# A two-layer hybrid decoder step on eight cores: a fourth PSUM bank for two MLPs, another order of table work, and other places in the queues for three transfers

**Profile.** One profiled execution on the slowest core, in us unless ns is written; L12 is line 12 of the kernel. 1 busy time (PEld: TensorE's weight loads), 2 busy tenths in 40 slices (PEclk: granted clock), 3 DMA queues, 4 the chain that ended last, 5 costly groups with the idle time before them and its releaser, 6 DMA issues.

```text
span 2279.3 us, 34987 instructions; the slowest of 8 cores (2265.8 to 2279.3 us)
## 1 busy us (share of the span) xinstructions
PE 1817.6 (80%) x10596; PEld 925.5 (41%) x10596; DVE 1319.1 (58%) x3121; ACT 976.8 (43%) x1883; POOL 476.9 (21%) x709
## 2 busy tenths in 40 slices
PE   5525888569887987877797878978798889888997
PEld 1222434225565654332254545334344344343343
DVE  7754655435655653556575475756555564656654
ACT  3325344225556543413355355434354455345422
POOL 2230021311222121223310221113122311222110
PEclk9757899779999998888999989999999999999999
DMA  7239546667775655577788557958677767766586
GB/s 155 63 53 186 96 83 102 137 143 127 124 114 93 112 108 88 90 165 182 163 168 198 89 98 153 182 108 141 116 129 129 114 105 133 121 116 107 122 148 120
DMA packets 161461, 283.85 MB, mean 125 GB/s; under 512 B 44144, under 2 KB 99568, under 8 KB 159728
## 3 DMA queue, kind: packets, MB, share of 16 engines
q0 software_dynamic: 59328, 211.84, 56.6%
q1 hardware_dynamic: 101952, 69.78, 10.8%
HBM read 461.08 MB, written 31.72 MB: 216 GB/s over the span
## 4 chain that ended last, share of the span: by engine, by line
PE 47%; DVE 19%; ACT 14%; issue 11%; DMA 6%; SPq 2%; DVEq 1%; ACTq 0%; POOL 0%; POOLq 0%
PE ps L642 13%; PE ps L655 12%; PE ps L2318 7%; PE ps L1828 4%; ACT arena L694 2%; PE ps L2330 2%; PE ps L1498 2%; PE ps L1882 2%; DVE arena L747 2%; DVE arena L795 2%; ACT L711 1%; DMA ret_s<-arena 1%; DMA arena<-wo 1%; DMA y_scr<-arena 1%; DVE arena L1249 1%
## 5 line engine op out<-in xcount | busy, mean ns | idle before, releaser
L642 PE MATMUL ps<-arena 128*128 128x512 bf16 (+1 forms) x3520 | 730.8, 360 | 79.5 <-DVE arena L747 47.1
L642 PEld LDWEIGHTS ps<-arena 128*128 128x128 bf16 x3520 | 342.3, 102 | 386.8 <-issue 149.1
L655 PE MATMUL ps<-arena 128*128 128x512 bf16 (+1 forms) x1760 | 339.7, 348 | 25.0 <-DVE arena L747 19.8
L694 ACT ACTIVATE arena<-ps,consts_sb 128x512 f32<-128x512 f32 (+1 forms) x220 | 157.4, 715 | 405.2 <-PE ps L642 266.9
L655 PEld LDWEIGHTS ps<-arena 128*128 128x128 bf16 x1760 | 170.0, 99 | 170.5 <-issue 42.5
L2318 PE MATMUL ps<-arena 128*128 128x512 bf16 (+1 forms) x960 | 196.3, 356 | 52.7 <-DVE arena L2411 16.1
L747 DVE TENSOR_TENSOR arena<-arena,ps 128x512 bf16<-128x512 f32 (+1 forms) x220 | 127.0, 590 | 168.1 <-ACT arena L711 129.9
L565 POOL DMA_DIRECT2D arena<-wgu x176 | 96.5, 549 | 526.6 <-PE ps L642 315.8
L758 DVE TENSOR_TENSOR x<-x,ps 128x512 f32<-128x512 f32 (+1 forms) x160 | 93.9, 592 | 166.6 <-PE ps L655 166.3
L795 DVE SCALAR_TENSOR_TENSOR arena<-ps,consts_sb,arena 128x511 f32<-128x511 f32 x132 | 98.6, 747 | 133.4 <-ACT arena L694 132.9
L2318 PEld LDWEIGHTS ps<-arena 128*128 128x128 bf16 x960 | 94.3, 101 | 145.3 <-issue 72.9
(11 more groups left out here) (249 smaller groups left out, 2547.1 us busy)
## 6 DMA issues: line engine op xcount, KB each, us to landing
arena<-wgu POOLq DMA_DIRECT2D x176, 512.0 KB, 6.6
arena<-wd POOLq DMA_DIRECT2D x80, 512.0 KB, 6.3
arena<-wc POOLq DMA_DIRECT2D x64, 512.0 KB, 6.1
arena<-wab POOLq DMA_DIRECT2D x40, 512.0 KB, 8.3
arena<-wo POOLq DMA_DIRECT2D x32, 512.0 KB, 7.7
x<-xp SPq DMA_DIRECT2D x8, 1024.0 KB, 13.1
arena<-hg SPq DMA_DIRECT2D x32, 256.0 KB, 6.8
hg_s<-arena SPq DMA_DIRECT2D x32, 256.0 KB, 6.3
```

Of the source, the lines that this page charges most:

```text
L642: ins = mm(bank(K, use)[:, 0:n], lhsT=w[:, 0 if kind == "G" else 1, k, :], rhs=F.hF[:, k, c0:c0 + n], start=k == 0, stop=k == KT - 1)
L655: ins = mm(bank(K, use)[:, 0:n], lhsT=w, rhs=F.actT[:, j, c0:c0 + n], start=j == 0, stop=j == FH - 1)
L694: nc.scalar.activation(out=cb[:, c0:c0 + n], in_=b[:, 0:n], func=AF.Identity, bias=K.consts[:, cbo + f:cbo + f + 1], scale=K.consts[:, cw2 ...
```

**Timings so far.**

| | us |
|---|---|
| median of three timed executions | 2362.38 (2284.12 to 2421.32) |
| profiled execution, its own time | 2280.85 |
| span of its slowest core (the cores: 2265.8 to 2279.3) | 2279.3 |
| TensorE busy (share of the span) | 1817.6 (80%) |
| VectorE busy | 1319.1 (58%) |
| ScalarE busy | 976.8 (43%) |
| GpSimd busy | 476.9 (21%) |
| mean granted TensorE clock, by core | 0.914 to 0.918 |

**Computes.**

```python
def _trunk(x, pos, s5_re, s5_im, ret, hg, conv, p):     # on the prompt (8 x 2048) and on the samples (128 x 4)
    for layer in range(2):
        h = _rmsnorm(x, p['norm_mix'][layer])
        y = _ab_mixer(h, ...) if layer == 0 else _hgrn_mixer(h, ...)
        x = x + y
        h = _rmsnorm(x, p['norm_ffn'][layer])
        x = x + _conv_ffn(h, conv[layer], ...)
    return _rmsnorm(x, p['norm_final'])

def _ab_mixer(h, ...):                                   # layer 0
    u, q, k, v, g = split(h @ w_in)                      # 512 columns each
    y_s5, s_re, s_im = _s5(u, ...)                       # 32 groups of 16 channels, 64 complex states each
    q, k = _rotary(q, pos), _rotary(k, pos) * RET_DK ** -0.5
    o, ret_new = _retention(q, k, v, ret0)               # 4 heads of 128, chunks of 128 tokens
    o = o * rsqrt(mean(o * o) + eps)
    return concat([y_s5, silu(g) * o]) @ w_out, s_re, s_im, ret_new

def _s5(u, ...):
    y = Re(C s) + D * u                                  # s: the scan of the complex states
    y = gelu(y)
    return y * sigmoid(y @ glu_w + glu_b)

def _conv_ffn(h, buf, w_gate, w_up, conv_w, conv_b, w_down):   # 1024 -> 2816 -> 1024
    gpre = h @ w_gate
    conv = conv_b + causal_depthwise_conv_3(concat([buf, gpre]))
    return (silu(conv) * (h @ w_up)) @ w_down
```

**Modification.** It does five things. In the steps of the layer 0 mixers of segments 2 and 3, bank P1 goes from the mixer to the MLP beside it, and the mixer's products that had it take X, P0 or Y. In the first step the output tables (`ye`) are built one place earlier, the `tab` products come ahead of the fourth scan step, and the retention tiles 1 and 2 are finished later. The load of the last output weights of the first step is put ahead of the first MLP loads in GpSimd's queue. In segment 1 SyncE issues y's read between the samples' units instead of ahead of them, and `s5y` comes after two units, not three. New retention states have three places in SBUF, not two.

```diff
--- before.py
+++ after.py
@@ -247,7 +247,7 @@
     p += [(("sy", 2), 5), (("ytr", NT - 1), 1), (("last",), 0), (("sy", 3), 5)]
     if s == SMP:
         ru = [(("ru", i), 1) for i in range(NSS)]
-        p += [(("s5s",), 6)] + ru[0:3] + [(("s5y",), 4)] + ru[3:] + [(("rend",), 8), (("ytr", NT), 4)]
+        p += [(("s5s",), 6)] + ru[0:2] + [(("s5y",), 4)] + ru[2:] + [(("rend",), 8), (("ytr", NT), 4)]
     else:
         p += [(("wait",), 16)]
     p += [(("glu", b), 6) for b in range(2 if s == SMP else 1)]
@@ -259,9 +259,9 @@
     def step(t):
         return [("sv", t), ("sb", t)]
 
-    p = [("col0",), ("vg", 0), ("sc", 0)] + step(0) + [("vg", 1), ("o", 0), ("kv", 0), ("sc", 1), ("yt", 0)] + step(1) + [("ye", 0), ("ytr", 0)]
-    p += [("vg", 2), ("o", 1), ("kv", 1)] + step(2) + [("ye", 1), ("yt", 1), ("vg", 3)] + step(3) + [("tab",), ("sc", 2), ("o", 2), ("kv", 2), ("ytr", 1)]
-    p += [("sy", 0), ("sy", 1), ("yt", 2), ("sy", 2), ("last",), ("sy", 3), ("sc", 3), ("ytr", 2)]
+    p = [("col0",), ("vg", 0), ("sc", 0)] + step(0) + [("vg", 1), ("o", 0), ("kv", 0), ("sc", 1), ("yt", 0), ("ye", 0)] + step(1) + [("ytr", 0), ("ye", 1)]
+    p += [("vg", 2), ("o", 1), ("kv", 1)] + step(2) + [("tab",), ("yt", 1), ("vg", 3)] + step(3) + [("sc", 2)]
+    p += [("sy", 0), ("sy", 1), ("ytr", 1), ("sy", 2), ("last",), ("sy", 3), ("o", 2), ("kv", 2), ("sc", 3), ("yt", 2), ("ytr", 2)]
     return p + [("o", 3), ("kv", 3), ("yt", 3), ("ytr", 3), ("wait",), ("glu", 0)]
 
 
@@ -381,6 +381,7 @@
 
 
 FB = (0, 1, 2)
+FOUR = ((1, 1), (2, 0))
 P0, P1, X, Y, Z = 3, 4, 5, 6, 7
 
 
@@ -404,15 +405,18 @@
     if x[0] == "F":
         _, s, l, (kind, *a) = x
         name = {"G": gate(s), "U": "fu", "D": "fd", "ss": "fss"}.get(kind)
+        fb = FB + (P1,) if (s, l) in FOUR else FB
         if name:
             for ci in parts(s):
-                out.append(((name, s, l, *a, ci), FB[n["F"] % 3]))
+                out.append(((name, s, l, *a, ci), fb[n["F"] % len(fb)]))
                 n["F"] += 1
         return out
     _, stage, s, (kind, *a) = x
 
+    second = X if stage == "ab" and s >= 2 else P1
+
     def p(use):
-        out.append((use, (P0, P1)[n["P"] % 2]))
+        out.append((use, (P0, second)[n["P"] % 2]))
         n["P"] += 1
 
     if kind in ("xss",):
@@ -427,7 +431,7 @@
     elif kind == "tab":
         out += [(("it", "k", q, g2), (X, Y)[g2]) for q in range(4) for g2 in range(2)]
     elif kind == "vg":
-        out += [(("v", s, a[0]), P0), (("g", s, a[0]), P1)]
+        out += [(("v", s, a[0]), P0), (("g", s, a[0]), second)]
     elif kind == "sc" and stage == "ab":
         out += [(("asc", s, a[0]), Y), (("ktr", s, a[0]), P0)]
     elif kind == "o" and stage == "ab":
@@ -439,7 +443,7 @@
     elif kind == "sv":
         out += [(("sv", s, a[0]), Y)]
     elif kind == "sy":
-        out += [(("sy", s, a[0], 0), X), (("sy", s, a[0], 1), P1)]
+        out += [(("sy", s, a[0], 0), X), (("sy", s, a[0], 1), P1 if s < 2 else P0)]
     elif kind == "s5s":
         out += [(("s5v",), X)]
     elif kind == "s5y":
@@ -451,10 +455,10 @@
     elif kind == "rend":
         out += [(("rtr", s, NT), Y)]
     elif kind == "glu":
-        out += [(("glu", s, a[0], mo), (P0, P1, X, Z)[mo]) for mo in range(4)]
+        out += [(("glu", s, a[0], mo), (P0, P1 if s < 2 else Y, X, Z)[mo]) for mo in range(4)]
     elif kind == "out":
         for ci in parts(s):
-            out.append((("out", stage, s, a[0], ci), (P0, P1, Z)[n["o"] % 3]))
+            out.append((("out", stage, s, a[0], ci), (P0, second, Z)[n["o"] % 3]))
             n["o"] += 1
     elif kind == "oss":
         for ci in parts(s):
@@ -1196,9 +1200,12 @@
         dst = K.y_d[t, :, :, 2 * h:2 * h + 2].rearrange("g c f n -> c g (f n)")
         src = L.yG[rows].rearrange("p (g f) n -> p g f n", f=4)[:, :, 2 * h:2 * h + 2].rearrange("p g f n -> p g (f n)")
         nc.sync.dma_start(out=dst, in_=src).then_inc(K.D["yw_out"](s, h, t), 16)
-    if h == 1:
-        K.sp.wait_ge(K.D["yw_out"], s, 1, 7)
-        nc.sync.dma_start(out=L.ygb.rearrange("p t f n -> p t (f n)"), in_=K.y_d.rearrange("t g c f n -> (g c) t (f n)")).then_inc(K.D["y_in0"](s), 16)
+
+
+def unshuffled_sp(K, s):
+    nc, L = K.nc, K.L
+    K.sp.wait_ge(K.D["yw_out"], s, 1, 7)
+    nc.sync.dma_start(out=L.ygb.rearrange("p t f n -> p t (f n)"), in_=K.y_d.rearrange("t g c f n -> (g c) t (f n)")).then_inc(K.D["y_in0"](s), 16)
 
 
 def unshuffle_s_sp(K):
@@ -1730,9 +1737,9 @@
         V.wait_ge(S["ss_v"])
     V.wait_ge(S["r_kv"], i)
     V.wait_ge(K.D["s0_in%d" % (i % R_SLOTS)], "r", i)
-    if i >= 2:
-        V.wait_ge(K.D["out_so%d" % (i % 2)], "r", i - 2)
-    v.scalar_tensor_tensor(out=flat(L.so[i % 2]), in0=flat(L.s0[i % R_SLOTS]), scalar=float(RET_GAMMA[h] ** 4), in1=bank(K, ("rkv", i)), op0=ALU.mult,
+    if i >= 3:
+        V.wait_ge(K.D["out_so%d" % (i % 3)], "r", i - 3)
+    v.scalar_tensor_tensor(out=flat(L.so[i % 3]), in0=flat(L.s0[i % R_SLOTS]), scalar=float(RET_GAMMA[h] ** 4), in1=bank(K, ("rkv", i)), op0=ALU.mult,
                            op1=ALU.add).then_inc(S["r_state"](i), 1)
     if a == 3:
         V.wait_ge(S["r_o"], i)
@@ -1741,7 +1748,7 @@
 
 def rets_store_sp(K, i):
     K.sp.wait_ge(K.S["r_state"], i)
-    K.nc.sync.dma_start(out=quad_dram(K.ret_s, i // 4, i % 4), in_=K.L.so[i % 2]).then_inc(K.D["out_so%d" % (i % 2)]("r", i), 16)
+    K.nc.sync.dma_start(out=quad_dram(K.ret_s, i // 4, i % 4), in_=K.L.so[i % 3]).then_inc(K.D["out_so%d" % (i % 3)]("r", i), 16)
 
 
 def rets_end_pe(K):
@@ -1968,12 +1975,12 @@
             K.nc.scalar.copy(out=L.psw[64:128, 0:n], in_=b[0:64, 0:n]).then_inc(S["a_sw2"](s, j, ci), 1)
         if s == 0 and j in (4, 7):
             s5_it_act(K, j // 7)
-        if s == 0 and j == 7:
-            s5_ce_act(K)
     if kind == "tab":
         s5_k_act(K)
     if kind == "vg":
         ret_vg_act(K, s, *a)
+        if s == 0 and a[0] == 0:
+            s5_ce_act(K)
     if kind == "o":
         ret_ss_act(K, s, *a, ("ao", s, *a), 128)
         ret_rs_act(K, s, *a)
@@ -2105,13 +2112,13 @@
     if kind == "ru":
         for i in (0, 1) if a[0] == 0 else (a[0] + 1,):
             rets_unit_pool(K, i)
+    if kind == "glu" and a[0] == (1 if s == SMP else 0):
+        m_next_pool(K, ("ab", s, 10), "g_ps", s, a[0], 3)
     if s == 0 and kind == "glu":
         wait_setup(K, K.pool)
         K.pool.wait_ge(K.D["y_in0"], s)
         for n in range(F_RING):
             f_load_pool(K, n)
-    if kind == "glu" and a[0] == (1 if s == SMP else 0):
-        m_next_pool(K, ("ab", s, 10), "g_ps", s, a[0], 3)
     if kind == "out" and a[0] % 2 == 1:
         m_next_pool(K, ("ab", s, 11 + a[0] // 2), "o_ps", "ab", s, a[0], end)
 
@@ -2149,6 +2156,8 @@
         rope_sp(K, 3)
     if kind == "sy" and a[0] % 2 == 1:
         unshuffle_sp(K, s, a[0] // 2)
+        if a[0] == 3 and s != SMP:
+            unshuffled_sp(K, s)
     if kind == "wait" and s == 0:
         s5_store_sp(K)
     if kind == "last" and s == NSEG - 1:
@@ -2170,6 +2179,8 @@
             rets_store_sp(K, i - 1)
         if i > 0 and i - 1 + R_SLOTS < NSS:
             rets_load_sp(K, i - 1 + R_SLOTS)
+        if i == 4:
+            unshuffled_sp(K, s)
         if i == 7:
             s5s_out_sp(K)
             unshuffle_s_sp(K)
@@ -2200,10 +2211,11 @@
     L.ysk, L.yGs = at(b0, [32, NSS]), at(b0 + 512, [32, NSS], BF16)
     t0 = ar.cur
     L.T = ar.alloc([32, 128], BF16)
+    y0 = ar.cur
     L.YE = [ar.alloc([16, 9, 16], BF16) for _ in range(2)]
     i0 = ar.cur
     L.IT = [ar.alloc([16, 128], BF16) for _ in range(2)]
-    L.so = [at(i0 + i * 512, [4, 128]) for i in range(2)]
+    L.so = [at(i, [4, 128]) for i in (i0, i0 + 512, y0)]
     L.vm = [at(i0 + 1024 + i * 256, [512], BF16) for i in range(2)]
     L.oT = at(i0 + 1536, [4, 128])
     e0 = ar.cur
```

**Predicted.** No engine fills the time: TensorE stands still for transfers or PSUM banks. Savings of 10 + 11 + 16 = 37 us off the profiled 2281 us gave 2244 us, range 2210 to 2315.

**After the run.** Change in run time: -0.82%.

The changed kernel took 2266.98 us (median of six executions, 2261.47 to 2384.59), the kernel before beside it 2285.57 us (2279.93 to 2421.32). The ratio is 0.9918, 95% interval 0.9893 to 0.9943: 0.8% faster, about 18 us, where 37 us had been forecast.

A forecast was written before the change was run, and what follows sets the result against it.

The forecast's parts named there:

- First step: Segment 0: output weights issued ahead of MLP loads save about 6 us, earlier tables about 5, part given back; minus 10 us.
- Second step: Segment 1: y's read later and a third state place take waits off the chain; transfers then limit; minus 11 us.
- Fifth and sixth step: Segments 2 and 3 of layer 0: fourth MLP bank saves a third of 60.5 us waits, 20 us, less 4.
- the loop of ScalarE and VectorE through two convolution buffers: MLP beside segments 2 and 3: said to set the pace in long stretches, not shortened by a fourth bank; no size.
- The mixer's price: Mixers of segments 2 and 3 of layer 0: gate and state products now share a bank, costing 4 us.
- The way it might have ended slower: State and gate products stop TensorE in eight retention tiles, 8 x 4 us, GLU held 12; about 2305 us; slower 0.04.

**Why the forecast was right in direction and wrong in size.**

**What decided the time.** The change gains 22 us in its first two steps and loses 6 us in the two steps with the fourth bank (the fifth and sixth); the timed ratio (0.9918) says 18 us in all. With the exchange of bank P1 alone taken back, the two steps take 509.4 us, not 515.8, as they did before the change (510.0). The gain is that of the queues and the order of work; the bank exchange works against it.

**First step: right in kind, too small.** The forecast was 10 us: about 6 for the output weights that stood behind five MLP loads, 5 for the earlier tables, a little given back. Measured were 6.7 us ahead of the output projection and 9.6 us in it, and 14.8 us of lead at its end (219.9 to 205.1 us). With the load put back behind the MLP loads, the projection took 21.6 us, not 14.9. The earlier tables and the other moves of this step were not tried one by one, so the 6.7 us ahead of the projection have no single cause shown. The MLP loads did come later with little harm to the second step, as forecast: 2.2 us of the lead was lost at its start (gap 2.6 to 4.8 us, and 2.6 again with the load put back).

**Second step: right, but for the stores.** The forecast was that y's writes and VectorE's waits for state stores leave the chain, for 11 us; the stretch from the last q/k product to the first output product went from 245.9 to 234.8 us, 11.1 us. Five other kernels with the same order in this step gave 231.7 to 235.6 us, so 10 to 14 us. Y's writes left the chain; the stores did not leave it. The new limit was the one named, the transfers: in the changed kernel one state store still stands in the chain for 17.8 us. With y's read put back ahead of the samples' units the stretch took 237.9 us, with y's writes and three loads of states in the chain instead of stores.

**Fifth and sixth step: the step that failed.** The forecast took a third of the 60.5 us that MLP products waited for banks, 20 us, as the gain, and 4 us as the mixer's price. The bank waits of these products did fall, even by more, from 60.5 to 18.0 us. But that was not time won: TensorE's waits of all kinds in these steps added up to 96.6 us before and 100.7 us after. It runs one queue in order, and what it no longer waited at an MLP's gate or up product it waited at later ones. With P1 taken from the mixer and given to nobody the two steps took 518.9 us; with it given to the MLPs 515.8. Between these two kernels the waits at MLP products fell by 27.0 us and all waits by 0.3 us. The fourth bank is worth 3 us there, not 20.

A part of the reason stood in the forecast, as the loop of ScalarE and VectorE through two convolution buffers, but it was not priced. It is a wait of another engine: in the step of segment 3 ScalarE waited 41.6 us for VectorE to leave one of the two places before the change, and 40.7 us after it. A third place for that one MLP, added to the kernel with the sum of squares in bank Y, removed the wait and shortened the stretch from the last q/k product to the output projection from 181.6 to 175.9 us, more than the fourth bank gave in both steps. That 41 us of wait gave 5.7 us shows the same rule once more: ScalarE then waited 26.3 us for TensorE. Whether the third place gives as much with three banks, and what paces the MLP of the fifth step, no run shows.

**The mixer's price: 9.5 us, not 4, and elsewhere.** It is the two steps with P1 given to nobody, 518.9 us, less the two with the banks as before, 509.4. The forecast looked for it where the retention's gate and state products share bank X. Within the stretches from the last q/k product to the output projection it was 1.2 us a step. Most of it, 6.5 us, is one hand-over between the two steps: the gap there grew from 5.4 to 10.0 us and the input projection behind it from 32.7 to 34.6 us. The sum of squares behind the output projection lies in X; in the changed kernel the last output product has X directly ahead of it and segment 3's first product directly behind it. The chain there is VectorE's addition, 3.59 us of sums in one piece, a table load of 1.28 us, 0.70 and 0.64 us of ScalarE, and only then the next step's product, and the granted clock is 0.50, the lower of the two levels (1.2 GHz), when the sums run, after TensorE had worked 0.67 of 4 us. With the sum in bank Y, one word of the table, the gap was 5.0 us, not 10.7, and the two steps took 506.2 us: 3.8 us less than before the change, which is all that the exchange earns here with the hand-over out of the way.

By the Trainium skill, page "PSUM — Partial Sum Buffer", section "Specifications (TRN2)", a partition has eight banks; all eight had an owner here, so a fourth for the MLP was always one out of the mixer's five, and the run with P1 given to nobody is its price. The table load in the hand-over is as the page "ScalarE: Activation LUTs" of the Trainium skill, section "What ACT_TABLE_LOAD costs", has it, about 1283 ns; the trace agrees, 1.28 us.

**The way it might have ended slower** was named as stops of 4 us in each of eight retention tiles and 12 us at the GLU. They did not come. TensorE's waits at the value and gate products of the two steps, those for weights left out, were 3.9 us before and 4.1 us after, and the first step's stretch up to its output projection got shorter (128.6 to 121.9 us). The time given for that case, 2305 us, also leaves out the 21 us that the forecast had for the first two steps; with them it is 2284 us.

**What to carry to other kernels.**

The waits of one in-order engine for a buffer are no measure of what one more buffer earns: look at whether the engines that empty it wait too, and on what. Here TensorE's bank waits fell by 42 us and the bank won 3 us in two steps, while ScalarE's wait for its own two places, unchanged by the banks, was worth more when it was opened in one of them (5.7 us). Add up all waits of the engine, not those at the products that get the buffer. When products change banks by a table, list for each bank the neighbours in the order of work, across the borders of steps above all: a bank used by three neighbouring products, with a serial reduction in the middle, cost more than all the sharing inside the steps.

**What the runs showed of the hardware.**

The stand-still of 3.4 us at the border between the fifth and sixth step was paid twice. In the changed kernel TensorE was busy for 0.67 us of the 4 us ahead of the sum; the granted clock was 0.86 in those 4 us, 0.50 in the next 4, and the eight sums took 585 to 631 ns each, where the kernel before had 1.00 in the 4 us ahead of its last sum and 0.84 in the 11 us that followed. In the 20 us from the start of the last output product on, the eight cores had 0.66 to 0.74 in the changed kernel, and 0.91 to 1.00 in the kernel before and in the one with the sum in another bank.

One state store of 256 KB stood in the chain for 17.8 us, while the median time to landing of the 16 such stores there was 5.6 us. The DMA share was 0.98 in the 20 us from 420 to 440 us; the length of a single transfer there says little about its size.
